# Finished output columns turned in twos, and attention's sample outputs turned beside keys and queries

### What does this kernel compute?

```python
def trunk(x, c, start, ...):
    for i in range(DEPTH):                      # 0: recurrence, 1: attention
        h, gate = adaln(x, c, norm_w[i], ada_w[i], ada_b[i])
        ...
        x = x + gate * y
    return x, ...

def dilated_mixer(h, ...):
    q, k, v, z = jnp.split(h @ w_in, 4, axis=-1)
    q, k = rope(rmsnorm(q), pos), rope(rmsnorm(k), pos)
    ...                                         # three groups of 4 heads, windows 128, 512, 2048
    o = jnp.concatenate([outs[g] * lam[g][..., None] for g in range(3)], axis=2)
    return (o * jax.nn.silu(z)) @ w_out, rows
```

### Which lines change?

Before, column m - 1 is turned, copied and stored after every column m from 1 on. Now columns m - 2 and m - 1 are turned one after the other behind every even column m from 2 on, and columns 6 and 7 at the end. In attention steps 1 to 3 the turn of the sample outputs moves from the middle of the first two tiles of the second row unit to behind the turn of keys and queries of group 0, and from bank 2 to bank 3; `gate_seqs` moves behind the ninth weight piece, and the waits that guard the banks move with it.

```diff
--- before.py
+++ after.py
@@ -1910,7 +1910,8 @@
             pe.wait_ge(rows_done, tile_no(j, g // 2, CH) + 1)
             if g == 0 and j:
                 pe.wait_ge(pt_read, 2 * j)
-                pe.wait_ge(os1_read, j)
+                pe.wait_ge(vc_used, j)
+                pe.wait_ge(prow_done, j)
             if g == 2:
                 pe.wait_ge(kc_read, 4 * j + 1)
             if w:
@@ -1926,6 +1927,7 @@
             pe.wait_ge(qkt_read, 3 * j + 3)
             if j:
                 pe.wait_ge(o_read, 3 * j)
+                pe.wait_ge(os1_read, j)
             for r in range(CH):
                 c0 = 0 if r else P
                 last = pe.matmul(X[:, r, c0:2 * P], qkT[:, 0, 0, r * P:(r + 1) * P],
@@ -2109,8 +2111,10 @@
         def pe_turn(pe, a):
 
             pe.wait_ge(prow_done, a + 1)
+            if a < GH - 1:
+                pe.wait_ge(o_read, 3 * a + 3)
             for g in range(3):
-                last = pe.transpose(X[:, 2, g * P:(g + 1) * P], prow[:, g, :], ident[:])
+                last = pe.transpose(X[:, last_or(a, 2, 3), g * P:(g + 1) * P], prow[:, g, :], ident[:])
             last.then_inc(os_turned, 1)
 
         def pe_attention(pe, j):
@@ -2134,11 +2138,10 @@
                     pe_ms(pe, a)
 
             def in_second(place):
-                if place == "half":
-                    if old:
-                        pe_turn(pe, a)
                 if place in (("piece", 0), ("piece", 1)):
                     pe_qkt(pe, j, place[1])
+                if place == ("piece", 0) and old:
+                    pe_turn(pe, a)
                 if place == ("piece", 3):
                     if not old:
                         pe.wait_ge(ada_done, 4 + AH)
@@ -2535,7 +2538,7 @@
             def gate_seqs(a):
 
                 dve.wait_ge(os_turned, a + 1)
-                turned = X[:, 2, 0:6 * TS].rearrange("p (n t) -> p n t", t=TS)
+                turned = X[:, last_or(a, 2, 3), 0:6 * TS].rearrange("p (n t) -> p n t", t=TS)
                 chain(dve.tensor_reduce(out=mid_seqs, in_=turned[:, 2:4].rearrange("p y t -> p t y"), axis=AX_X, op=ALU.add))
                 outer, mid = oz[:, a:BH:2 * GH, TP:T], oz[:, GH + a, TP:T]
                 dve.tensor_tensor(mid, mid, mid_seqs, ALU.mult)
@@ -2569,7 +2572,6 @@
                 piece(7)
                 gate_o(a, 0)
                 rope(0, 4)
-                gate_seqs(a)
             else:
                 rope(0, 0)
                 rope(0, 1)
@@ -2586,6 +2588,8 @@
             piece(8)
             rope(1, 1)
             piece(9)
+            if old:
+                gate_seqs(a)
             piece(10)
             rope(1, 2)
             rope(1, 3)
@@ -2835,11 +2839,13 @@
                 act_attention(act, chain, j)
             for m in range(KD):
                 split_out(split_hi, "out1", m)
-                if m:
-                    act_y(act, m - 1)
-                    store_y(act, m - 1)
-            act_y(act, KD - 1)
-            store_y(act, KD - 1)
+                if m and m % 2 == 0:
+                    for y in (m - 2, m - 1):
+                        act_y(act, y)
+                        store_y(act, y)
+            for y in (KD - 2, KD - 1):
+                act_y(act, y)
+                store_y(act, y)
 
         @block.vector
         def _(dve):
@@ -2920,8 +2926,10 @@
             pe_last(pe)
             for m in range(KD):
                 pe_out(pe, "out1", m, range(BH))
-                if m:
+                if m and m % 2 == 0:
+                    pe_y(pe, m - 2)
                     pe_y(pe, m - 1)
+            pe_y(pe, KD - 2)
             pe_y(pe, KD - 1)
```

### Where does the old version spend its time?

How to read it: one execution, slowest core, us unless ns; L and a number is a source line. 1 busy time by engine, 2 the same in 40 slices (tenths; PEclk the granted TensorE clock), 3 DMA queues, 4 the chain that set the end, 5 groups by cost and what they waited for, 6 DMA issues and landing times.

```text
span 1075.5 us, 24573 instructions
## 1 busy us (share of the span) xinstructions
PE 1059.6 (99%) x10237; PEld 974.8 (91%) x10237; DVE 644.4 (60%) x1301; ACT 507.7 (47%) x1049; POOL 145.4 (14%) x167
## 2 busy tenths in 40 slices
PE   8999999999999999999999999999999999999998
PEld 5799999999999999989998789888988998899997
DVE  3785767676868685976446754644464446447333
ACT  4653444445454545464224555545455465467122
POOL 2000010100000000000000460243025203410000
PEclk9999999999999999999999999999999999999999
DMA  9862535363536364027534464426443544543432
GB/s 320 307 200 83 176 101 177 103 177 105 177 104 177 105 177 143 26 92 249 154 88 157 112 150 128 133 62 159 129 127 91 132 134 118 113 110 102 138 103 59
DMA packets 233300, 147.80 MB, mean 137 GB/s; under 512 B 8899, under 2 KB 227229, under 8 KB 232678
## 3 DMA queue, kind: packets, MB, share of 16 engines
q1 hardware_dynamic: 218544, 134.35, 43.6%
q10 hardware_dynamic: 14646, 11.89, 3.3%
HBM read 124.19 MB, written 22.02 MB: 136 GB/s over the span
## 4 chain that ended last, share of the span: by engine, by line
PE 93%; DVE 3%; ACT 2%; DMA 1%; issue 0%; SPq 0%; ACTq 0%; DVEq 0%
PE PJ L446 28%; PE PJ L1805 17%; PE PJ L1495 17%; PE PJ L467 9%; PE PJ L1864 2%; PE X L1293 2%; PE X L1352 1%; PE X L1954 1%; PE X L1473 1%; PE PJ L754 1%; DMA pre<-in_ada_w_dram 1%; PE PJ L493 1%; PE X L1920 1%; PE X L1475 1%; PE X L1366 1%; PE X L1380 1%
## 5 line engine op out<-in xcount | busy, mean ns | idle before, releaser
L446 PE MATMUL PJ<-h_hi,w_hi 128*128 128x288 f32 (+2 forms) x672 | 147.4, 301 | 0.6 <-ACT v_ L1009 0.6
L446 PE MATMUL PJ<-h_lo,w_hi 128*128 128x288 f32 (+2 forms) x672 | 143.8, 295 | 0.0
L446 PE MATMUL PJ<-h_hi,w_low 128*128 128x288 f32 x672 | 139.8, 296 | 0.0
L446 PEld LDWEIGHTS PJ<-h_hi,w_hi 128*128 128x128 f32 x672 | 108.1, 189 | 3.3 <-issue 3.1
L446 PEld LDWEIGHTS PJ<-h_lo,w_hi 128*128 128x128 f32 x672 | 108.5, 189 | 0.0
L412 ACT ACTIVATE w_hi<-raw 128x1024 fp32r<-128x1024 f32 (+1 forms) x91 | 92.8, 1035 | 31.5 <-PE PJ L1805 16.1
L446 PEld LDWEIGHTS PJ<-h_hi,w_low 128*128 128x128 f32 x672 | 106.5, 189 | 0.0
L467 PE MATMUL PJ<-w_hi,h_hi 128*128 128x256 f32 x320 | 91.1, 292 | 0.8 <-DVE q_ L1129 0.8
L419 DVE TENSOR_TENSOR w_low<-raw,w_hi 128x1024 fp32r<-128x1024 f32 x64 | 77.3, 1224 | 23.7 <-ACT w_hi L412 23.3
L467 PE MATMUL PJ<-w_low,h_hi 128*128 128x256 f32 x320 | 88.1, 283 | 0.0
L1495 PE MATMUL PJ<-oz_low,w_hi 128*128 128x256 f32 (+1 forms) x400 | 85.8, 296 | 0.0
(11 more groups left out here) (388 smaller groups left out, 2447.6 us busy)
## 6 DMA issues: line engine op xcount, KB each, us to landing
raw<-in_a_w_in_dram SPq DMA_DIRECT2D x48, 512.0 KB, 4.8
raw<-in_ada_w_dram SPq DMA_DIRECT2D x28, 512.0 KB, 3.9
kvc<-in_cache_kv_w_dram SPq DMA_DIRECT2D x24, 512.0 KB, 5.3
pre<-in_ada_w_dram SPq DMA_DIRECT2D x16, 512.0 KB, 9.9
s<-in_state_hgrn_dram SPq DMA_DIRECT2D x8, 1024.0 KB, 8.1
out_hgrn_sample_dram<-s ACTq DMA_DIRECT2D x8, 1024.0 KB, 5.3
raw<-in_a_w_out_dram SPq DMA_DIRECT2D x16, 512.0 KB, 4.6
raw<-in_b_w_in_dram SPq DMA_DIRECT2D x64, 128.0 KB, 2.3
```

What stands on the lines that cost most here:

```text
L446: last = nc.tensor.matmul(PJ[:, 2 * s + e, 0:n1 - n0], a[:, k, :], b[:, k, n0:n1], start=(k == 0 and i == 0), stop=(k == KD - 1 and i == 2))
```

### How fast was the old version?

| what | value |
| --- | --- |
| median of 3 runs | 1080.66 us (1079.57 to 1081.3) |
| profiled execution, its own time | 1077.29 us |
| its span | 1075.5 us |
| PE busy | 1059.6 us (99%) |
| DVE (VectorE) busy | 644.4 us (60%) |
| ACT (ScalarE) busy | 507.7 us (47%) |
| granted TensorE clock, share of full | 0.999 |

### Did it help?

| | median of 12 runs each, us | lowest to highest |
| --- | --- | --- |
| before | 1078.70 | 1076.83 to 1081.45 |
| after | 1080.55 | 1079.61 to 1083.10 |

What follows compares the result with a forecast made beforehand. The prediction took TensorE, busy 99% of the span, to bound the kernel where the change acts. It summed 1080.66 + 2.85 (waits) - 0.54 (saved returns) = 1083.0 us, range 1081.3 to 1084.3 us.

Steps and rivals of the forecast that it cites:

- the main cause: Output stage: ScalarE copies and stores two columns before splitting weights, so TensorE waits after columns 2, 4 and 6, 2.85 us.
- the added delay: Output stage, ScalarE: with two columns ahead, the split starts 2.05 us later, less about 0.64 us for an earlier turn.
- a way to no change: Output stage: two copies and stores cost little more than one, 0.70 us slack absorbs them; 1080.1 us; within 0.2%: chance 0.42.
- three waits of 0.95 us: Output stage, after columns 2, 4 and 6: TensorE waits for the late low half of a weight block, 2.85 us together.
- the failed step: Output stage and attention: each return from a turn to matmuls costs about 0.09 us; six removed save 0.54 us.
- a small saving of 0.27 us: Attention: one return from turn to matmuls goes in each of three steps, at about 0.09 us each if that price holds.
- the base: Whole kernel: the time before the change, 1080.66 us, to which the forecast added 2.85 us and from which it took 0.54 us.
- The class that had the highest chance: Whole kernel: slower by over 0.2%, chance 0.54, against 0.42 for within 0.2% and 0.04 for faster by over 0.2%.

### Why the prediction had the main cause right and missed the time

**The main cause.** The kernel became 0.24% slower because in the output stage ScalarE copies and stores two turned columns before it splits the weight block that TensorE needs in the middle of the next column. The low half of that block then comes late in columns 3, 5 and 7, and TensorE loses 0.84, 0.87 and 0.76 us there. Moving that one split ahead of the copies behind columns 2, 4 and 6, with everything else of the change kept, took the stage from 82.57 back to 80.09 us (80.05 before) and the time back to that of the kernel before (ratio 1.0001, 0.9988 to 1.0014).

**Which engine.** The prediction said that TensorE bounds the stage and that the added delay lies on ScalarE. That was right: with the output half of the change alone the same three waits appear and the stage takes 82.64 us. The Trainium skill (Perfetto Trace Analysis, Tensor Engine Instruction) says that ScalarE's and VectorE's queues are strictly first in, first out; the trace agrees, for the split started at 1022.13 us, right behind the second column's store issues. The prediction also named a way to no change, that two copies and stores back to back cost little more than one. They cost nearly twice as much: from the start of the copies to the split it took 4.00 us (1018.13 to 1022.13) instead of 2.05 us.

**Size of the waits.** Forecast were three waits of 0.95 us, 2.85 us in all. They measured 0.84, 0.87 and 0.76 us, 2.47 us in all. Most of the difference in column 3 comes from the failed step below, which had TensorE want the block 0.09 us too early (1023.16 us, where the weight load of the kernel before starts at 1023.25).

**The step that failed in the difference: what a return to matmuls costs.** The prediction took 0.09 us for each return from a turn to matmuls, from a matmul pair followed after 0.35 us instead of 0.26 us, and credited six returns that the change takes out with 0.54 us. Nothing was saved. In the trace the matmul behind a turn starts only 0.03 us after the start of the turn's last transpose, where transposes follow each other at 0.11 us, and the missing part appears behind that matmul. A turn of five transposes takes 0.54 us whether matmuls or another turn follow. With the waits gone, three fewer returns left the output stage at 80.09 us against 80.05 us.

**The attention half.** The forecast was a small saving of 0.27 us, at the same price per return, and no new wait. There was no new wait: with the attention half alone the kernel kept its time (ratio 1.0001, 0.9989 to 1.0013), and from attention's first matmul to the output stage it took 402.48 us, against 402.41 us before. The saving did not show either.

**The term that put the time outside the range: the base.** The absolute time was 1080.55 us, below the range of 1081.3 to 1084.3 us. The sum started from 1080.66 us, the median of three runs; twelve runs of the kernel before have a median of 1078.70 us, 1.96 us less, and lie between 1076.83 and 1081.45 us, and 31 later runs have one of 1079.53 us. From 1078.70 us the same sum gives 1081.0 us. The range allowed for an error in the difference and hardly for one in the base. The difference itself came out near, 2.3 us forecast against 2.52 us in the output stage and 2.6 us (1.5 to 3.8) by the ratio, but in part by luck: waits that were 0.38 us too long and a saving of 0.54 us that did not exist nearly cancelled. The class that had the highest chance, slower by over 0.2% (0.54), is the one in which the ratio lies, though its interval reaches below 0.2%.

### What carries over to other kernels?

An engine that both prepares the next operands and drains finished results serves TensorE by its program order: before results are bunched, look up which preparation stands behind them and how much slack it has. Here the low half had 0.70 us of slack and came 1.39 us later (35.21 us behind the stage's first matmul instead of 33.82). Put the preparation first where its inputs allow it; here the bunching then cost nothing (80.09 us against 80.05). Judge a price read from the distance between two instructions by the whole group: the pair behind a turn came 0.08 us late, and the turn with it took no longer. And give a forecast of the absolute time the spread of the base: here three runs placed the median 2 us above that of twelve.

### What did the runs show of the hardware?

- Issuing a column's two stores holds ScalarE longer than copying it: in the kernel after, the copies of column 1 took 0.60 + 0.27 us from 1020.15 us on, and the issues with their gaps filled the time from there until the split at 1022.13 us, 1.1 us. The Trainium skill (DMA: Bandwidth & Descriptors, Issuing engines are not separate DMA queues) calls the issuing engine's time usually small beside the DMA; the trace agrees, with 0.37 to 0.55 us for one of these issues against 2.7 to 2.8 us (medians) from issue to landing. Even so, 1.1 us is more than half of the 1.98 us (1020.15 to 1022.13) by which the second column puts off the split.
- Idle time listed for TensorE's matmuls understates a short wait. The list gave 0.59 us for the wait in column 3, while the starts of the matmuls show 0.74 us and 0.10 us more on the pair behind; with every turned column copied twice, six losses of about 0.28 us each were not listed at all. The weight loads show them better: 0.82 us in column 3, and six waits of 1.5 us in all with the doubled copies. The Trainium skill (Perfetto Trace Analysis, Tensor Engine Instruction) says that TensorE's end times are computed from the instruction and not observed; the trace fits that, as matmul pairs listed as 0.43 us long start every 0.27 us.
